# w_down read as float32 by every down stage instead of through a bf16 copy in DRAM

## The chip, the cores and the metric

The kernel runs on all 8 cores of one Trainium2 chip. Each core works on 2048 of the 16384 tokens, with all of the weights, and the cores exchange nothing. The metric is device time in microseconds (us) of the slowest core.

Of a core this text uses PE (TensorE, the matrix multiplier; PEld is its weight load), DVE (VectorE), ACT (ScalarE), POOL (GpSimd) and SP (SyncE). In this kernel POOL and SP compute nearly nothing: they issue transfers. POOL issues those that change the type from float32 to bf16 on the way, and all weight loads; SP issues those that keep the type. Both queues are served by the same 16 DMA engines of the core.

## The reference

One layer of a residual block. What matters here is its second half and the size of its weights (D_MODEL 2048, D_FF 5632):

```python
x = x + rms_norm(mix_out, ln_mix_post[l])

# ---- channel mixing: SwiGLU ----
hf = rms_norm(x, ln_ffn_pre[l])
g = jnp.einsum("bsd,df->bsf", hf, w_gate[l])
up = jnp.einsum("bsd,df->bsf", hf, w_up[l])
ff = jnp.einsum("bsf,fd->bsd", jax.nn.silu(g) * up, w_down[l])
x = x + rms_norm(ff, ln_ffn_post[l])
```

Ahead of it stands token mixing: an input projection (w_in), a short convolution and a pooling group, and an output projection (w_out). All inputs are float32. w_down is 5632 x 2048, 46.14 MB as float32, 23.07 MB as bf16.

## The kernel before, in words

**Tiles and passes.** A core's 2048 tokens are 4 tiles of 512 (t = 0 to 3). They are worked in two passes, p = 0 (tiles 0 and 1) and p = 1 (tiles 2 and 3); `par` is the tile within the pass. Activations lie transposed, channels on the 128 partitions. A pass is a fixed sequence of stages: `mix_pair` (input projection and mixers, weights "in"), `out_tile` twice ("out"), `std_pairs` twice and `gu_fast` ("gu", gate and up), `dn_tile(0)` and `dn_tile(1)` ("dn", down). The SwiGLU product of both tiles stays in SBUF in F0 and F1.

**Weights.** All weights stream through five slots of SBUF, `units[0..4]`, 128 x 4096 bf16 each. The list `stages` holds in order what is loaded, `slot_of` the slot of each entry. `emit_load` issues a load on POOL's queue; `pump` issues every load whose slot is free, and `done` (called when PE's matmuls of a unit have been emitted) frees the slot. So up to five loads are out at a time, and each waits for PE to be finished with the slot's earlier unit. In `gu_fast` slot 4 holds sums of weights and four slots are left for loads.

A down stage of one tile is 8 steps `c2` of 256 output channels each. A step uses three units: 16, 16 and 12 of the 44 row blocks of w_down (4096, 4096 and 3072 columns of a slot), for 32, 32 and 24 matmuls of 128x512. There are four down stages (two passes, two tiles), and each of them reads all of w_down.

**Copies in DRAM.** `convert` issues, on POOL's queue, a transfer from DRAM to DRAM that casts float32 to bf16; it rotates over four semaphores cv0 to cv3, and a fifth one waits for the first. `conv_out` makes a bf16 copy of w_out during the first mix, `conv_dn` one of w_down (`wd_bf`, 32 pieces, one at each of the first 32 groups of `gu_fast` of pass 0), and `conv_gu` one of the first six gate and up units (at steps 0 to 5 of `dn_tile(0)` of pass 0). A load from a copy reads bf16; a load from an input ("in", most of "gu") reads float32 and casts on its way into the slot.

**Work beside the matmuls in pass 0.** `side_g(n)` is called at the end of each group n of `gu_fast`. It prepares the statistics of tiles 2 and 3: `load_chunk` loads one 128x512 float32 piece of x into `Tt[7]` on SP's queue, one group later `act_square` squares it on ACT, and `stat_mm` adds the squares up on PE one group later still. There is one buffer for the piece, so the next load waits until the square has read it. In `dn_tile(0)` of pass 0, `side_d0` loads two such pieces of tile 2 a step, in `dn_tile(1)` `side_d1` loads those of tile 3, and both scale them on DVE into XG, the input of pass 1. `dn_tile(1)` of either pass also reloads x1 of the two tiles (8 transfers of 512 KB each) and stores the finished tile (8 of 512 KB).

**Order.** The program is written out by hand, engine by engine, each in order. ACT and DVE empty PSUM between these side jobs: an ACT instruction that waits for a piece of x holds back the ACT copies queued behind it, and PE waits for these in `gu_fast` (line 446 is the copy, line 449 the square, line 452 the DVE adds, line 455 the DVE scaling, line 420 nearly all matmuls, line 460 the statistics matmul, line 364 the unit load, line 389 `convert`, line 517 `load_chunk`).

Of the kernel before, what the change touches and what calls it, by code (L numbers as in the profile page):

```python
# [6 lines left out]
BF16 = mybir.dt.bfloat16  # L7
# [127 lines left out]
def build_program():  # L135
    nc = bass.Bass("TRN2", target_bir_lowering=False)
# [7 lines left out]
    w_dn_d = nc.dram_tensor("wst_dn", [8, 128, 11264], F32, kind="ExternalInput").ap()  # L144
    yT = nc.dram_tensor("yT", [NTILE, 128, KC, TT], F32, kind="ExternalOutput").ap()
    wo_bf = nc.dram_tensor("wo_bf", [8, 128, 4096], BF16, kind="Internal").ap()
    wd_bf = nc.dram_tensor("wd_bf", [8, 128, 11264], BF16, kind="Internal").ap()
    gu_bf = nc.dram_tensor("gu_bf", [2 * STD_P, 128, 4096], BF16, kind="Internal").ap()
    x1d = nc.dram_tensor("x1d", [2, 128, KC, TT], F32, kind="Internal").ap()
    rsd = nc.dram_tensor("rsd", [2, 128, TT], F32, kind="Internal").ap()  # L150
# [8 lines left out]
    with ExitStack() as es:  # L159
# [24 lines left out]
        def next_bank(hold=False):  # L184
            for _ in range(9):
                b = rr["bank"]
                rr["bank"] = (b + 1) % 8
                if b not in held:
                    break
            else:  # L190
                raise RuntimeError("no free bank")
            if hold:
                held.add(b)
            return P.alloc("ps", b)
# [17 lines left out]
        def next_sq(lo=0):  # L212
            i = rr["sq"]
            if i < lo:
                i = lo
            rr["sq"] = (i + 1) % NSQ
            return P.alloc("sq", i)

        def sqv(q):
            t = Tt[7 + q.i // 2][:].bitcast(BF16)  # L220
            return t[:, (q.i % 2) * TT:(q.i % 2 + 1) * TT]
# [43 lines left out]
        def Kx(k, where=0):  # L265
            _, n, b = xsb(where)
            return [(n, b + 2 * k), (n, b + 1 + 2 * k)]
# [38 lines left out]
        def KU(s):  # L306
            return [("U", s, n) for n in range(4)]
# [32 lines left out]
        def emit_load(n):  # L340
            st = stages[n]
            s = slot_of[n]
            size = 4096
            reads = []
            if st[0] == "in":
                src = w_in_d[2 * st[1] + st[2]]
            elif st[0] == "out":
                src = wo_bf[st[1]]
                reads = [("wo", st[1])]
            elif st[0] == "gu":  # L350
                if st[2] and st[1] < 2 * STD_P:
                    src = gu_bf[st[1]]
                    reads = [("gb", st[1])]
                else:
                    src = w_gu_d[st[1]]
            else:
                size = 4096 if st[2] < 2 else 3072
                src = wd_bf[st[1]][:, st[2] * 4096:st[2] * 4096 + size]
                reads = [("wd", st[1], i) for i in range(4)]
            after = Kx(9) if n == 0 else Kx(13) if n < 4 else []  # L360
            b = 2048 if size == 4096 else 1024
            dst = units[s][:, 0:size].rearrange("p (a b) -> p a b", b=b)
            src = src.rearrange("p (a b) -> p a b", b=b)
            P.dma("pool", lambda e: e.dma_start(out=dst, in_=src).then_inc(sems[f"u{s}"], 16),  # L364
                  f"u{s}", reads=reads, writes=KU(s), after=after)

        def pump():
            while st_state["load"] < len(stages):
                n = st_state["load"]
                if prev_of[n] is not None and prev_of[n] not in finished:  # L370
                    return
                emit_load(n)
                st_state["load"] = n + 1
# [12 lines left out]
        def convert(dst, src, key):  # L386
            i = rr["cv"]
            rr["cv"] = (i + 1) % 4
            P.dma("pool", lambda e: e.dma_start(out=dst, in_=src).then_inc(sems[f"cv{i}"], 16),
                  f"cv{i}", writes=[("cv", i), key])  # L390

        def conv_out(u):
            convert(wo_bf[u].rearrange("p (a b) -> p a b", b=2048), w_out_d[u].rearrange("p (a b) -> p a b", b=2048),
                    ("wo", u))

        def conv_dn(c, i):
            convert(wd_bf[c][:, i * 2816:(i + 1) * 2816].rearrange("p (a b) -> p a b", b=1408),
                    w_dn_d[c][:, i * 2816:(i + 1) * 2816].rearrange("p (a b) -> p a b", b=1408), ("wd", c, i))

        def conv_gu(u):  # L400
            convert(gu_bf[u].rearrange("p (a b) -> p a b", b=2048), w_gu_d[u].rearrange("p (a b) -> p a b", b=2048),
# [46 lines left out]
        def act_square(out, in_, reads, writes):  # L448
            P.op("act", lambda e: e.activation(out=out, in_=in_, func=AF.Square), reads=reads, writes=writes)  # L449
# [9 lines left out]
        def stat_mm(bank, q, first, last_):  # L459
            P.op("pe", lambda e: e.matmul(banks[bank.i][:], lhsT=ones[:], rhs=sqv(q), start=first, stop=last_),  # L460
                 reads=[q, "ones"], writes=[bank])
# [52 lines left out]
        def load_chunk(t, kc, i):  # L514
            h = P.alloc("t", i)
            extra = [("sq", 0), ("sq", 1)] if i == 7 else []
            P.dma("sp", lambda e: e.dma_start(out=Tt[i][:], in_=xt[t][:, kc, :]).then_inc(sems[f"st{i}"], 16),
                  f"st{i}", writes=[h] + extra)
            return h
# [599 lines left out]
        for p in range(2):  # L1119
# [59 lines left out]
            def side_g(n):  # L1179
                if p != 0:  # L1180
                    return
                if n < 32:
                    conv_dn(n // 4, n % 4)
                if 1 <= n < 33:
                    q = next_sq(2)
                    act_square(sqv(q), Tt[7][:], [xs_state["h"], ("sq", 0), ("sq", 1)], [q])
                    xs_state["sq"].append(q)
                if 2 <= n < 34:
                    tp, kc = divmod(n - 2, KC)
                    if kc == 0:  # L1190
                        xs_state["b"] = next_bank(hold=True)
                    stat_mm(xs_state["b"], xs_state["sq"].pop(0), kc == 0, kc == KC - 1)
                    if kc == KC - 1:
                        xs_norm(tp)
                if n < 32:
                    xs_state["h"] = load_chunk(2 + n // KC, n % KC, 7)

            def xs_norm(tp):
                b = xs_state["b"]
                h = P.alloc("t", 7)  # L1200
                P.op("act", lambda e: e.activation(out=Tt[7][:], in_=banks[b.i][:], func=AF.Ln, scale=1.0 / D, bias=EPS),
                     reads=[b], writes=[h, ("sq", 0), ("sq", 1)])
                P.op("act", lambda e: e.activation(out=Tt[7][:], in_=Tt[7][:], func=AF.Exp, scale=-0.5),
                     reads=[h], writes=[h, ("sq", 0), ("sq", 1)])
                release(b)
                P.dma("sp", lambda e: e.dma_start(out=rsd[tp], in_=Tt[7][:]).then_inc(sems[f"rs{tp}"], 16), f"rs{tp}",
                      reads=[h, ("sq", 0), ("sq", 1)], writes=[("rsd", tp)])
            finished.discard("sums")
            gu_fast(side_g)

            def side_d0(c2):
# [135 lines left out]
```

## Time and profile before

| what | us |
|---|---|
| device time, median of 3 runs | 2570.09 (2565.49 to 2571.55) |
| span of the profiled execution, slowest core (core 0) | 2580.6 |
| spans of the 8 cores | 2549.4 to 2580.6 |
| PE busy on core 0 | 2465.8 (96%) |
| DVE, ACT, POOL busy | 1064.1, 640.3, 163.6 |

Of the profiled execution only its span is told; it is 10.5 us longer than the median of the three timed runs. The profile's slices of 64.5 us show two things at once: PE busy and the clock that PE was granted, and how busy the 16 DMA engines were. A DMA share of 1.0 means that in this stretch some packet was under way on every engine all the time. The profile counts the bytes of a transfer as they are written: a unit of 128x4096 is 1024 KB also where 2048 KB of float32 are read for it. Bytes that cross the DRAM are therefore worked out from the kind of transfer: twice the counted ones for a load that casts, three times for a cast from DRAM to DRAM (float32 read, bf16 written).

### The profile page before, as it was taken

How to read it: one execution, taken by the hardware profiler on the slowest of the kernel's cores; microseconds unless marked ns; L12 is line 12 of the kernel's file. 1: busy time of each engine (PE TensorE's matmuls, PEld its weight loads, DVE VectorE, ACT ScalarE, POOL GpSimd, SP SyncE). 2: the span in 40 equal slices, each digit the busy share in tenths (PEclk: the TensorE clock that was granted, in tenths of full speed). 3: DMA queues.
4: the chain of work that ended last, by engine and by line, in shares of the span. 5: the costliest groups of instructions: out<-in, count | busy, mean ns of one | idle time of the engine just before them, and what ended most of it. 6: DMA issues, size and time to landing. Idle time of an engine off the chain costs nothing.

```text
span 2580.6 us, 31635 instructions; the slowest of 8 cores (2549.4 to 2580.6 us)
## 1 busy us (share of the span) xinstructions
PE 2465.8 (96%) x11348; PEld 1112.6 (43%) x11576; DVE 1064.1 (41%) x1613; ACT 640.3 (25%) x1188; POOL 163.6 (6%) x312
## 2 busy tenths in 40 slices
PE   5999999999988999999999999999999999999995
PEld 2444444444433434444444444444444444444442
DVE  4545446444433444112225553474544544300213
ACT  2333334122222222111113333441222222111110
POOL 0000000000000000110000000000000000000000
PEclk8999999999998999999999999999999999999998
DMA  9779367999997993998874634655445445344762
GB/s 216 163 106 132 131 218 173 172 144 149 149 149 127 150 148 87 255 220 280 278 167 98 164 66 165 227 197 129 83 85 95 82 85 95 107 153 159 251 231 95
DMA packets 75769, 398.63 MB, mean 154 GB/s; under 512 B 8352, under 2 KB 10656, under 8 KB 45984
## 3 DMA queue, kind: packets, MB, share of 16 engines
q0 software_dynamic: 44800, 303.06, 56.8%
q1 hardware_dynamic: 30816, 93.55, 11.5%
q8 instruction: 94, 1.54, 0.2%
q14 instruction: 59, 0.48, 0.1%
HBM read 527.12 MB, written 71.83 MB: 232 GB/s over the span
## 4 chain that ended last, share of the span: by engine, by line
PE 80%; DMA 13%; DVE 3%; issue 2%; ACT 1%; SPq 0%; DVEq 0%; ACTq 0%
PE bank L420 79%; DMA tt<-xt 11%; DMA F<-xt 2%; DVE XG L455 2%; ACT tt L449 1%; PE bank L460 1%; DMA rsd<-tt 1%; PE bank L835 1%; PE bank L412 0%; DVE unit L452 0%; DVE XG L452 0%; DVE F L455 0%; SPq L502 0%; ACT tt L437 0%; ACT tt L434 0%
## 5 line engine op out<-in xcount | busy, mean ns | idle before, releaser
L420 PE MATMUL bank<-XG,unit 128*128 128x512 bf16 x7544 | 1706.7, 384 | 45.9 <-ACT tt L446 33.1
L420 PEld LDWEIGHTS bank<-XG,unit 128*128 128x128 bf16 x7696 | 758.6, 99 | 972.2 <-issue 126.3
L420 PE MATMUL bank<-F,unit 128*128 128x512 bf16 x3011 | 675.9, 383 | 3.5
L420 PEld LDWEIGHTS bank<-F,unit 128*128 128x128 bf16 x3072 | 302.9, 99 | 370.4 <-issue 33.1
L452 DVE TENSOR_TENSOR tt<-tt 128x512 f32<-128x512 f32 (+1 forms) x120 | 82.9, 691 | 539.7 <-ACT tt L449 538.7
L452 DVE TENSOR_TENSOR bank<-bank,tt 128x512 f32<-128x512 f32 x152 | 106.3, 699 | 408.3 <-PE bank L420 402.5
L449 ACT ACTIVATE tt<-bank 128x512 bf16<-128x512 f32 (+1 forms) x160 | 95.0, 596 | 623.8 <-PE bank L420 573.2
L446 ACT ACTIVATE tt<-bank 128x512 f32<-128x512 f32 x228 | 134.1, 595 | 371.7 <-PE bank L420 370.6
L452 DVE TENSOR_TENSOR unit<-unit 128x1024 bf16<-128x1024 bf16 x304 | 196.1, 686 | 13.5 <-DMA unit<-wst_gu 3.1
L452 DVE TENSOR_TENSOR F<-bank,tt 128x512 bf16<-128x512 f32 x138 | 95.2, 691 | 119.7 <-PE bank L420 98.8
L364 POOL DMA_DIRECT2D unit<-wst_gu x88 | 46.6, 530 | 983.6 <-PE bank L420 907.3
L984 ACT ACTIVATE tt<-bank 128x512 f32<-128x512 f32 x114 | 67.8, 597 | 155.7 <-DVE bank L452 120.4
L364 POOL DMA_DIRECT2D unit<-wd_bf x96 | 50.8, 530 | 589.5 <-PE bank L420 556.7
L455 DVE SCALAR_TENSOR_TENSOR F<-F,constsb,tt 128x512 f32<-128x512 f32 (+1 forms) x88 | 64.5, 745 | 35.2 <-ACT tt L437 35.2
L455 DVE SCALAR_TENSOR_TENSOR XG<-XG,constsb,tt 128x512 f32<-128x512 f32 (+1 forms) x88 | 61.9, 744 | 31.2 <-ACT tt L437 30.8
L452 DVE TENSOR_TENSOR tt<-bank,tt 128x512 f32<-128x512 f32 x76 | 52.5, 691 | 42.3 <-PE bank L420 42.2
L460 PE MATMUL bank<-tt,ones 128*128 128x512 bf16 x126 | 45.2, 425 | 19.7 <-ACT tt L449 11.2
L644 DVE TENSOR_TENSOR F<-F,bank 128x512 f32<-128x512 f32 x32 | 22.0, 687 | 101.1 <-PE bank L420 98.6
L446 ACT ACTIVATE F<-bank 128x512 f32<-128x512 f32 x104 | 61.6, 593 | 2.8 <-PE bank L420 2.8
L449 ACT ACTIVATE tt<-tt 128x512 bf16<-128x512 f32 x32 | 20.1, 628 | 160.2 <-DMA tt<-xt 160.2
L609 ACT ACTIVATE F<-bank 128x512 f32<-128x512 f32 (+1 forms) x72 | 39.4, 548 | 77.1 <-PE bank L420 54.8
L455 DVE SCALAR_TENSOR_TENSOR XG<-F,constsb,tt 128x512 bf16<-128x512 f32 x80 | 54.5, 744 | 4.7 <-ACT tt L437 4.7
(67 smaller groups left out, 820.1 us busy)
## 6 DMA issues: line engine op xcount, KB each, us to landing
unit<-wst_gu POOLq DMA_DIRECT2D x88, 1024.0 KB, 10.2
unit<-wd_bf POOLq DMA_DIRECT2D x64, 1024.0 KB, 7.8
unit<-wst_in POOLq DMA_DIRECT2D x32, 1024.0 KB, 10.2
unit<-wo_bf POOLq DMA_DIRECT2D x32, 1024.0 KB, 5.2
unit<-wd_bf POOLq DMA_DIRECT2D x32, 768.0 KB, 7.2
wd_bf<-wst_dn POOLq DMA_DIRECT2D x32, 704.0 KB, 23.0
F<-xt SPq DMA_DIRECT2D x32, 512.0 KB, 9.6
tt<-xt SPq DMA_DIRECT2D x64, 256.0 KB, 13.0
```

Of the source, the lines that this page charges most:

```text
L364: P.dma("pool", lambda e: e.dma_start(out=dst, in_=src).then_inc(sems[f"u{s}"], 16), f"u{s}", reads=reads, writes=KU(s), after=after)
L420: inst = e.matmul(out, lhsT=pairs[n][0], rhs=pairs[n][1], start=(start and n == 0), stop=(stop and n == nk - 1), skip_group_check=lax)
L446: P.op("act", lambda e: e.activation(out=out, in_=in_, func=AF.Copy), reads=reads, writes=writes)
L449: P.op("act", lambda e: e.activation(out=out, in_=in_, func=AF.Square), reads=reads, writes=writes)
L452: P.op("dve", lambda e: e.tensor_tensor(out=out, in0=in0, in1=in1, op=op), reads=reads, writes=writes)
L455: P.op("dve", lambda e: e.scalar_tensor_tensor(out=out, in0=in0, scalar=cst(c), in1=in1, op0=ALU.mult, op1=ALU.mult), reads=list(reads) + ...
L460: P.op("pe", lambda e: e.matmul(banks[bank.i][:], lhsT=ones[:], rhs=sqv(q), start=first, stop=last_), reads=[q, "ones"], writes=[bank])
L609: OP("act", lambda e: e.activation(out=out, in_=in_, func=AF.Copy), reads, writes)
L644: OP("dve", lambda e: e.tensor_tensor(out=y, in0=pp, in1=banks[bB.i][:], op=ALU.mult), reads=hp + [bB], writes=hy)
L835: P.op("pe", lambda e: e.matmul(banks[self.sb.i][:], lhsT=ones[:], rhs=self.sqbuf(i), start=(i == 0), stop=(i == KC - 1)), reads=[self.q[i ...
L984: P.op("act", lambda e: e.activation(out=Tt[h.i][:], in_=banks[bank.i][:], func=AF.Silu), reads=[bank], writes=[h])
```

## The change

The DRAM tensor `wd_bf`, the function `conv_dn` and its 32 calls in `side_g` go. `emit_load` takes every down unit from the input `w_dn_d`, with the cast in the transfer; sizes, slots and order of the loads stay. With the copy goes the load's dependence on it (`reads`).

```diff
     wo_bf = nc.dram_tensor("wo_bf", [8, 128, 4096], BF16, kind="Internal").ap()
-    wd_bf = nc.dram_tensor("wd_bf", [8, 128, 11264], BF16, kind="Internal").ap()
     gu_bf = nc.dram_tensor("gu_bf", [2 * STD_P, 128, 4096], BF16, kind="Internal").ap()
...
             else:
                 size = 4096 if st[2] < 2 else 3072
-                src = wd_bf[st[1]][:, st[2] * 4096:st[2] * 4096 + size]
-                reads = [("wd", st[1], i) for i in range(4)]
+                src = w_dn_d[st[1]][:, st[2] * 4096:st[2] * 4096 + size]
...
-        def conv_dn(c, i):
-            convert(wd_bf[c][:, i * 2816:(i + 1) * 2816].rearrange("p (a b) -> p a b", b=1408),
-                    w_dn_d[c][:, i * 2816:(i + 1) * 2816].rearrange("p (a b) -> p a b", b=1408), ("wd", c, i))
-
...
             def side_g(n):
                 if p != 0:
                     return
-                if n < 32:
-                    conv_dn(n // 4, n % 4)
                 if 1 <= n < 33:
```

Only POOL's queue has other instructions; PE, DVE, ACT and SP have the same ones in the same order. POOL in `gu_fast` of pass 0, at the end of the 32 groups and over into the first down units, before (u0 to u4 are the slots' semaphores, cv0 to cv3 those of `convert`; unit<-wst_gu is a gate or up unit):

```order
L364 DMA unit<-wst_gu 128x4096 [waits dve,pe,u3]
L389 DMA wd_bf<-wst_dn 128x2816 [waits cv2]
L364 DMA unit<-wst_gu 128x4096 [waits dve,pe,u0]
L389 DMA wd_bf<-wst_dn 128x2816 [waits cv3]
L364 DMA unit<-wst_gu 128x4096 [waits dve,pe,u1]
L364 DMA unit<-wst_gu 128x4096 [waits dve,pe,u2]
L364 DMA unit<-wst_gu 128x4096 [waits dve,pe,u3]
L364 DMA unit<-wd_bf 128x4096 [waits dve,pe]
L364 DMA unit<-wd_bf 128x4096 [waits u0]
```

The same place with the change:

```order
L362 DMA unit<-wst_gu 128x4096 [waits dve,pe,u3]
L362 DMA unit<-wst_gu 128x4096 [waits dve,pe,u0]
L362 DMA unit<-wst_gu 128x4096 [waits dve,pe,u1]
L362 DMA unit<-wst_gu 128x4096 [waits dve,pe,u2]
L362 DMA unit<-wst_gu 128x4096 [waits dve,pe,u3]
L362 DMA unit<-wst_dn 128x4096 [waits dve,pe]
L362 DMA unit<-wst_dn 128x4096 [waits u0]
```

The casts from DRAM to DRAM between the unit loads are gone, and with them their waits for cv0 to cv3; the first down units stand at the same place and read another tensor. POOL in `dn_tile(0)` of pass 0, steps 0 to 2, before (gu_bf<-wst_gu is `conv_gu`):

```order
L364 DMA unit<-wd_bf 128x4096 [waits u1,pe]
L389 DMA gu_bf<-wst_gu 32x16384 [waits cv0]
L364 DMA unit<-wd_bf 128x3072 [waits u2,pe]
L364 DMA unit<-wd_bf 128x4096 [waits u3,pe]
L364 DMA unit<-wd_bf 128x4096 [waits u4,pe]
L389 DMA gu_bf<-wst_gu 32x16384 [waits cv1]
L364 DMA unit<-wd_bf 128x3072 [waits u0,pe]
```

And with the change:

```order
L362 DMA unit<-wst_dn 128x4096 [waits u1,pe]
L387 DMA gu_bf<-wst_gu 32x16384
L362 DMA unit<-wst_dn 128x3072 [waits u2,pe]
L362 DMA unit<-wst_dn 128x4096 [waits u3,pe]
L362 DMA unit<-wst_dn 128x4096 [waits u4,pe]
L387 DMA gu_bf<-wst_gu 32x16384
L362 DMA unit<-wst_dn 128x3072 [waits u0,pe]
```

The order is the same one; what one unit load reads has doubled, and the first four `conv_gu` wait for no earlier `convert` any more.

## Rows read from the trace of the kernel before

**Rows 1.** The page's first lines: the span of core 0, busy time by engine.

```profile
span 2580.6 us, 31635 instructions; the slowest of 8 cores (2549.4 to 2580.6 us)
PE 2465.8 (96%) x11348; PEld 1112.6 (43%) x11576; DVE 1064.1 (41%) x1613; ACT 640.3 (25%) x1188; POOL 163.6 (6%) x312
```

**Rows 2.** Stretches: length, busy by engine, clock, DMA share, GB/s written.

```profile
472.00:1027.00 555.00, 517.58 (x2282) 230.32 (x2328) 239.31 (x352) 138.60 (x236) 40.02 (x76) 0.96 0.90 138
1744.00:2242.00 498.00, 493.73 (x2251) 224.49 (x2297) 239.42 (x352) 117.66 (x196) 23.24 (x44) 1.00 0.48 87
1022.00:1188.00 166.00, 164.21 (x750) 74.67 (x764) 26.77 (x38) 17.51 (x33) 18.40 (x35) 1.00 0.96 246
1188.00:1335.00 147.00, 146.28 (x664) 66.28 (x675) 41.35 (x62) 18.79 (x33) 13.08 (x24) 0.99 0.86 255
2236.00:2402.00 166.00, 164.21 (x749) 74.67 (x764) 15.24 (x22) 17.96 (x33) 15.31 (x29) 1.00 0.52 177
2402.00:2555.00 153.00, 150.83 (x664) 67.30 (x675) 30.56 (x47) 19.88 (x35) 10.04 (x19) 0.96 0.56 193
```

**Rows 3.** PE in order of time: start, length, work, [idle before, releaser].

```profile
782.78 9.44 PE L420 MATMUL bank<-XG,unit 128*128 128x512 bf16 x32 [12.96 <-ACT tt L446]
...
1029.24 159.02 PE L420 MATMUL bank<-F,unit 128*128 128x512 bf16 x721
...
1188.31 146.60 PE L420 MATMUL bank<-F,unit 128*128 128x512 bf16 x659
...
1341.66 0.38 PE L460 MATMUL bank<-tt,ones 128*128 128x512 bf16 x1
...
2243.80 159.05 PE L420 MATMUL bank<-F,unit 128*128 128x512 bf16 x721
...
2402.93 150.61 PE L420 MATMUL bank<-F,unit 128*128 128x512 bf16 x659
```

**Rows 4.** Chain of waits within 600 to 700 us: start, length, what.

```profile
by line: DMA tt<-xt 103.0%; ACT tt L449 4.5%; issue 0.8%; ACTq L125 0.1%; SPq L125 0.1%
...
639.81 11.32 DMA tt<-xt
...
651.21 0.64 ACT tt L449
...
651.92 13.39 DMA tt<-xt
```

**Rows 5.** Four stretches with the DMA engines fully busy, columns as above.

```profile
484.00:516.00 32.00, 31.84 (x147) 14.43 (x148) 13.87 (x12) 3.65 (x7) 2.68 (x6) 1.00 0.99 167
600.00:700.00 100.00, 96.14 (x432) 43.02 (x439) 45.61 (x69) 25.68 (x46) 8.41 (x16) 0.98 1.01 149
1070.00:1150.00 80.00, 79.63 (x365) 36.32 (x371) 12.03 (x17) 8.69 (x16) 8.44 (x16) 1.00 0.99 227
1250.00:1300.00 50.00, 49.74 (x228) 22.63 (x232) 10.78 (x16) 6.51 (x12) 5.16 (x9) 1.00 1.00 308
```

**Rows 6.** Transfers issued from 1022 to 1335 us: count, KB each, median us to landing.

```profile
unit<-wd_bf POOLq DMA_DIRECT2D x32, 1024.0 KB, 10.8
unit<-wd_bf POOLq DMA_DIRECT2D x16, 768.0 KB, 10.1
tt<-xt SPq DMA_DIRECT2D x32, 256.0 KB, 14.4
F<-x1d SPq DMA_DIRECT2D x16, 512.0 KB, 14.3
gu_bf<-wst_gu POOLq DMA_DIRECT2D x6, 1024.0 KB, 18.6
yT<-F SPq DMA_DIRECT2D x8, 512.0 KB, 4.0
tt<-rsd SPq DMA_DIRECT2D x2, 256.0 KB, 10.4
F<-pool_w POOLq DMA_DIRECT2D x1, 512.0 KB, 22.9
```

**Rows 7.** One x piece in a quiet moment: to landing, min/median/max.

```profile
DMA to landing us min/median/max: 2.7/2.7/2.7
```

## Prediction

> **What bounds the kernel now.** I read the page's first lines, then busy time by stretches, then PE in order of time at the edges of the stages, the chain of waits inside one stretch, and last the transfers. PE is busy for 96% of the span [rows 1], so a change can win only where PE idles or is slow, and loses wherever it makes PE wait. The stretches tell where that is [rows 2]. `gu_fast` of pass 0 (472 to 1027) takes 555 us with PE idle for 37 of them and a clock of 0.96; the same stage of pass 1 (1744 to 2242) takes 498 us with PE idle for 4 and a clock of 1.00. Between them the DMA share falls from 0.90 to 0.48. The four down stages (1022 to 1335, 2236 to 2555) are bound by PE: it is idle for only 2 of their 313 us in pass 0, although the DMA engines there are at 0.96 and 0.86.
>
> The chain of waits between 600 and 700 us is nothing but the pieces of x, one after the other [rows 4]: a piece needs 11 to 13 us to land, ACT squares it in 0.64 us, and the next load is issued. A piece that meets little traffic takes 2.7 us [rows 7]. So `gu_fast` of pass 0 runs at the pace of a small transfer on crowded DMA engines; ACT waits for the piece, and PE for the copies queued behind it on ACT (12.96 us at one place [rows 3]).
>
> **What the DMA engines can do.** Four stretches have a share of 0.99 or more [rows 5]. The GB/s there count written bytes; the bytes that cross the DRAM are more. From 484 to 516 there are float32 unit loads almost alone: 2 x 167 = 334 GB/s. From 600 to 700 a group moves one unit load (2.10 MB read), one piece of wd_bf (1.44 read, 0.72 written) and one piece of x (0.26): 4.52 MB for 2.03 counted, and 149 x 4.52/2.03 = 332. From 1070 to 1150 a down step moves 2.88 MB of bf16 weights, one `conv_gu` (3.15) and two pieces of x (0.52): 6.55 for 4.46 counted, and 227 x 1.47 = 334. From 1250 to 1300, with reloads of x1 on SP, 308 and some 10 for the float32 side of pool_w: 318. Four mixes, one ceiling: 318 to 334 GB/s a core; I take 330. Where the engines are not full, the quotient is higher: 87 x 2 / 0.48 = 362 in `gu_fast` of pass 1 [rows 2]; that is the other bound of the rate.
>
> The Trainium skill ("HBM Reference", Specifications (TRN2)) says that the two cores of a pair share one memory, about 358 GB/s each when both stream, and about 425 for a core alone. The rows agree that there is a ceiling near the first of these, and lie 7 to 11% below it; all 8 cores stream at once here. By the page's 358 the sum below would be some 30 us smaller (an estimate), and still slower than before.
>
> **The change part by part.**
>
> *The 32 casts of w_down go.* POOL issues 32 fewer transfers; POOL is busy for 6% [rows 1], so the issue itself is worth nothing. The engines lose 32 x 2.16 = 69 MB. What is left in a group is 2.10 + 0.26 = 2.36 MB, 7.2 us at 330 GB/s, in a group that lasts 498/38 = 13.1 us in pass 1. The x piece, at 11 to 13 us the pacemaker, then has to land in less than about 12 us on engines that are half idle, and it does. What is late next is PE itself, as in pass 1. The stage should take 498 us and the 32 statistics matmuls that pass 1 lacks, at 0.22 us each (159.02/721 [rows 3]): 505. Gain 555 - 505 = 50 us. Bounds: only the idle time goes, 37; all of the difference to pass 1, 57.
>
> *The down loads double.* A stage reads 46.14 MB in place of 23.07. Down stages of pass 0, first load to last: 2 x 46.14 = 92.3 MB of weights; beside them [rows 6] 6 `conv_gu` x 3.15 = 18.9, 32 pieces of x x 0.26 = 8.4, 16 reloads x 0.52 = 8.4, 8 stores = 4.2, rsd 0.5, pool_w 1.0. Together 133.7 MB; before it was 87.6, 265 us at 330 GB/s and thus inside PE's 313. Now it is 405 us. The loads start at 1022, when PE frees the slots, and the queue never empties: by steps, c2 = 0 to 5 of the first tile need 5.77 + 3.15 + 0.52 = 9.44 MB, 28.6 us, for 19.9 us of PE work (159/8), and later steps 17.5 us for the loads alone with reloads and stores on top. Five slots hold 27 us of PE work at most, which is spent in the first three steps. So the engines bound both tiles. With 2 us to the first byte and 5.3 us for the 24 matmuls of the last unit, PE ends at 1022 + 2 + 405 + 5 = 1434, where it ended at 1335: +99. Some of the last bytes are pieces of x and not weights, but the statistics matmul that follows 7 us behind the stage (1341.66 [rows 3]) waits for the DVE adds queued behind them, so that at most these 7 us come back. I take +95. Bounds: 362 GB/s gives 369 in place of 405, +59 by the same steps; 318 gives 420, +110.
>
> PE will then wait for a unit some 4 us at a time, and idle stretches lower its clock: 32 matmuls took 9.44 us after the idle 12.96, and 7 us at full clock (32 x 0.22) [rows 3]. Even at a clock of 0.86 the 306 us of matmuls need 356, less than 405; I cost it at nothing, because PE waits for the loads anyway.
>
> *Down stages of pass 1.* No `conv_gu` and no x pieces. First tile: 46.14/330 = 140 us for 159 us of PE: hidden, but for a first unit that lands 1 to 2 us later. Precedent: from 484 to 516, one float32 unit in 7 us of PE time (32 x 0.22), nearly the same load, and PE is busy for 31.8 of 32 us [rows 5]. Second tile: 46.14 and two reloads and the stores, 12.6, make 58.7 MB, 178 us for 151 us of PE [rows 3]; the lead in the slots (four units, 23 us of DMA) covers nearly all. I take +6 for both, bounds 0 and +25.
>
> *The dropped dependence* (`reads`) frees nothing: the first down load waits for PE's and DVE's release of its slot before and after.
>
> **Sum.** -50 + 95 + 6 = +51. The terms are differences on the slowest core's trace; its span of 2580.6 lies 10.5 above the median of the runs, and I put the difference on the median: 2570.1 + 51 = 2621 us.
>
> **The rivals.**
>
> *A. The down loads keep up, and the kernel is faster.* The bytes grow in stages that have idle DMA time by the share in pass 1 (0.52, 0.56 [rows 2]), and if the ceiling is one of queue mix and not of bytes, plain reads in long rows could run quicker. From 378 GB/s on (133.7 MB in 354 us, PE late by 44) pass 0 costs less than the casts gave. At 400 GB/s the down stages cost 334 + 7 - 313 - 4 = +24: 2570 - 50 + 24 = 2544. Against it: the stretch with float32 unit loads almost alone is one of the four, and it shows 334. 6%. (By the same page of the Trainium skill, 425 GB/s alone, this would happen if the neighbour core were out of step; in pass 0 both read without pause, and no row shows such a rate.)
>
> *B. The ceiling is 362.* Then +59 in pass 0 and +3 in pass 1: 2570 - 50 + 62 = 2582. For it: the quotient in the quiet stretch; against it: a share below 1 overstates the rate, since engines overlap less there. 14%.
>
> *C. The ceiling is 318 and pass 1 is bound too.* SP's transfers beside the loads gave the lowest of the four rates, and both second tiles have them. +110 and, in pass 1, (2 x 46.14 + 12.6)/318 = 330 us against 313, +13: 2570 - 50 + 123 = 2643. 12%.
>
> *D. The casts were not what crowded the pieces of x*, and half of the gain does not come: a piece queues behind unit loads alone and still takes 12 us. 2570 - 25 + 101 = 2646. Against it: the same engines are at a share of 0.48 in pass 1 with these unit loads. 6%.
>
> **How the numbers follow.** Forecast 62%, its own range 2600 to 2640. With B, C and D taken in, 2588 to 2654 leaves out A, the low part of B and a tail of stalls that add up. Under 0.3% (8 us) a measurement of this kernel can't be told from no change. Faster: A and a little of what lies between A and B, 0.07; within 0.3%: 0.04; slower: 0.89.
>
> **What would show it.** `gu_fast` of pass 0 at about 505 us with a DMA share near 0.55, pieces of x landing in under 9 us, and a chain there that runs over PE; if it stays over 530, the first term is wrong. The down stages of pass 0 at about 405 us with a share of 0.98 or more and some 90 us in which PE waits for unit<-wst_dn; float32 units landing 20 us and more after their issue. If PE stays busy there, the ceiling is wrong. Pass 1: the first tile unchanged at 159 us with a share near 0.9, the second up to 10 us longer.

## The result, and the profile after

The changed kernel is slower: 2662.0 us median against 2570.8, ratio 1.0362 (1.0344 to 1.0379), some 92 us. The forecast was 2621 with a range up to 2654, so the sign is right and the size is not: four fifths of what was expected came on top (41 us on 51). All times of kernels below are given as ratios to the kernel before, with the 95% interval; a few executions of every kernel are disturbed on one die or both, and the ratios leave these out.

The page's first lines after, from core 1, the slowest, to be held against [rows 1]:

```profile
span 2661.5 us, 31799 instructions; the slowest of 8 cores (2640.4 to 2661.5 us)
PE 2464.5 (93%) x11576; PEld 1106.6 (42%) x11576; DVE 1063.5 (40%) x1613; ACT 643.5 (24%) x1188; POOL 146.7 (6%) x280
```

PE is as busy as before, and the span is longer by 81 us: in sum the loss is PE waiting. The same stretches as in [rows 2], columns as there; the third and fourth are the two down stages of pass 0, the fifth what follows them, the last two the down stages of pass 1:

```profile
463.00:972.00 509.00, 504.60 (x2329) 227.80 (x2327) 239.22 (x353) 141.40 (x236) 23.22 (x44) 1.00 0.64 106
972.00:1200.00 228.00, 175.43 (x745) 74.64 (x745) 22.81 (x33) 17.37 (x32) 16.33 (x31) 0.89 1.01 166
1200.00:1385.00 185.00, 150.87 (x675) 65.99 (x675) 34.51 (x52) 18.81 (x34) 13.05 (x24) 0.94 1.02 200
1385.00:1415.00 30.00, 7.48 (x33) 3.20 (x32) 7.67 (x11) 1.19 (x3) 0.53 (x1) 0.66 0.70 148
2309.00:2473.00 164.00, 161.57 (x742) 72.69 (x740) 11.35 (x17) 17.37 (x32) 13.22 (x25) 0.99 0.97 166
2473.00:2635.00 162.00, 148.67 (x676) 65.59 (x674) 30.01 (x46) 19.17 (x34) 10.04 (x19) 0.99 0.94 192
```

`gu_fast` of pass 0 takes 509 us where it took 555, with PE idle for 4. The down stages of pass 0 take 413 us, and behind them stands a stretch that had no counterpart before: 30 us in which PE works for 7.5. The down stages of pass 1 run from 2312.94 to 2634.41 by the rows of PE below, 321.5 us behind a wait of 2.43, where they took 309.7 [rows 3].

In `gu_fast` the chain of waits between 600 and 700 us, all pieces of x in [rows 4], is now PE, and a piece lands in 3.7 to 8.6 us where it took 11 to 14:

```profile
by line: PE bank L414 98.4%; PE bank L454 1.7%
```

```profile
DMA to landing us min/median/max: 3.7/6.3/8.6
```

PE in order of time (as [rows 3]) shows where it waits in pass 0: some 6 to 9 us once a step in the first tile from its third step on, 1 to 3 us for every second unit or so in the second, there once 18.93, and 22.52 at the statistics matmul behind the stage (line 454, 460 before):

```profile
976.09 7.07 PE L414 MATMUL bank<-F,unit 128*128 128x512 bf16 x32 [2.17 <-DMA unit<-wst_dn]
...
1126.41 21.85 PE L414 MATMUL bank<-F,unit 128*128 128x512 bf16 x88 [7.61 <-DMA unit<-wst_dn]
...
1339.41 45.37 PE L414 MATMUL bank<-F,unit 128*128 128x512 bf16 x200 [18.93 <-DMA unit<-wst_dn]
...
1414.20 0.59 PE L454 MATMUL bank<-tt,ones 128*128 128x512 bf16 x1 [22.52 <-DVE tt L446]
...
2312.94 160.66 PE L414 MATMUL bank<-F,unit 128*128 128x512 bf16 x736 [2.43 <-DMA unit<-wst_dn]
...
2613.89 20.52 PE L414 MATMUL bank<-F,unit 128*128 128x512 bf16 x88 [3.58 <-DMA unit<-wst_dn]
```

The last two rows are the start of the first down stage of pass 1 and the end of the second. Before, the matmul of line 454 had no wait at all [rows 3]. DVE in the same place (line 449 scales a piece of x, line 446 adds up squares) shows what it waited for:

```profile
1382.36 0.75 DVE L449 SCALAR_TENSOR_TENSOR XG<-tt,constsb 128x512 bf16<-128x512 f32 x1 [6.09 <-DMA tt<-xt]
1389.04 0.75 DVE L449 SCALAR_TENSOR_TENSOR XG<-tt,constsb 128x512 bf16<-128x512 f32 x1 [5.92 <-DMA tt<-xt]
1395.40 0.75 DVE L449 SCALAR_TENSOR_TENSOR XG<-tt,constsb 128x512 bf16<-128x512 f32 x1 [5.61 <-DMA tt<-xt]
1402.58 0.75 DVE L449 SCALAR_TENSOR_TENSOR XG<-tt,constsb 128x512 bf16<-128x512 f32 x1 [6.44 <-DMA tt<-xt]
1403.25 0.69 DVE L446 TENSOR_TENSOR tt<-tt 128x512 f32<-128x512 f32 x1
1404.11 0.69 DVE L446 TENSOR_TENSOR tt<-tt 128x512 f32<-128x512 f32 x1 [0.17 <-DVE tt L446]
...
1410.40 2.08 DVE L449 SCALAR_TENSOR_TENSOR XG<-tt,constsb 128x512 bf16<-128x512 f32 x3 [1.52 <-DMA tt<-xt]
1412.40 0.68 DVE L446 TENSOR_TENSOR tt<-tt 128x512 f32<-128x512 f32 x1
```

PE finished the last down matmul at 1385, and the pieces of x came in one per 6 to 7 us until 1403 and the last four by 1411. The transfers issued from 972 to 1385 (count, KB each, median us to landing, as [rows 6]) hold the ones that kept them back: four units of the next stage's input weights, unit<-wst_in, and a fifth just after.

```profile
unit<-wst_dn POOLq DMA_DIRECT2D x29, 1024.0 KB, 33.8
...
tt<-xt SPq DMA_DIRECT2D x29, 256.0 KB, 22.8
...
unit<-wst_in POOLq DMA_DIRECT2D x4, 1024.0 KB, 24.1
```

### The profile page after: what moved, and what is told of

Same layout as the page of the kernel before. It is cut to its first block, busy times and chain, and to the rows that moved or that the text cites. A ratio compares the mean times of both kernels' runs of the same rounds, so it can differ in the third digit from the quotient of the medians.

```text
span 2661.5 us, 31799 instructions; the slowest of 8 cores (2640.4 to 2661.5 us)
## 1 busy us (share of the span) xinstructions
PE 2464.5 (93%) x11576; PEld 1106.6 (42%) x11576; DVE 1063.5 (40%) x1613; ACT 643.5 (24%) x1188; POOL 146.7 (6%) x280
## 4 chain that ended last, share of the span: by engine, by line
PE 75%; DMA 20%; DVE 3%; issue 1%; ACT 0%; SPq 0%; DVEq 0%; POOL 0%; ACTq 0%; POOLq 0%
PE bank L414 74%; DMA unit<-wst_dn 12%; DMA tt<-xt 4%; DMA F<-xt 2%; DVE XG L449 2%; DMA yT<-F 1%; PE bank L454 1%; DMA unit<-wst_gu 1%; PE bank L829 1%; DVE unit L446 0%; DVE XG L446 0%; SPq L496 0%; PE bank L406 0%; DVE F L446 0%; DVE F L449 0%
## 5 line engine op out<-in xcount | busy, mean ns | idle before, releaser
L414 PE MATMUL bank<-XG,unit 128*128 128x512 bf16 x7696 | 1689.7, 380 | 6.4 <-DMA unit<-wst_gu 2.5
L414 PE MATMUL bank<-F,unit 128*128 128x512 bf16 x3072 | 693.1, 386 | 101.8 <-DMA unit<-wst_dn 98.7
L449 DVE SCALAR_TENSOR_TENSOR XG<-tt,constsb 128x512 bf16<-128x512 f32 x32 | 23.5, 750 | 186.0 <-DMA tt<-xt 186.0
L362 POOL DMA_DIRECT2D unit<-wst_dn x96 | 50.9, 531 | 700.5 <-PE bank L414 643.6
## 6 DMA issues: line engine op xcount, KB each, us to landing
tt<-xt SPq DMA_DIRECT2D x64, 256.0 KB, 10.5
```

What stands on the lines that cost most here:

```text
L414: inst = e.matmul(out, lhsT=pairs[n][0], rhs=pairs[n][1], start=(start and n == 0), stop=(stop and n == nk - 1), skip_group_check=lax)
L449: P.op("dve", lambda e: e.scalar_tensor_tensor(out=out, in0=in0, scalar=cst(c), in1=in1, op0=ALU.mult, op1=ALU.mult), reads=list(reads) + ...
```

## The experiments

The theory after the result had three parts: the casts' going is worth what was forecast; the down stages move bytes at a fixed rate; and the loss behind the stage comes from the next stage's input units, which the byte sum had left out. Each was tried by itself.

**Only the casts go.** The changed kernel with bf16 down loads, taken from rows of w_out's copy, so that the down product is that of other weights:

```diff
-                src = w_dn_d[st[1]][:, st[2] * 4096:st[2] * 4096 + size]
+                src = wo_bf[st[1]][:, 0:size]
+                reads = [("wo", st[1])]
```

> The casts of w_down go, but every down load stays a bf16 load (of rows of w_out's copy, so the down product is not the reference's). Theory (crowded DMA engines made the pieces of x the pace of gu_fast): gu_fast of pass 0 falls from 548-558 us to 509-513 as in the changed kernel, the down stages stay at 304-310 us in both passes, total 2570 - 44 = about 2526. Rival (part of the 44 us has to do with how down loads or the later stages run, or the gain comes from elsewhere): gu_fast above 525, total 2545 or more.

Ratio 0.9786 (0.9742 to 0.9830), 55 us faster than before. Its stretches on the slowest core (`gu_fast` and down stages of pass 0, the same of pass 1):

```profile
464.00:975.00 511.00, 505.81 (x2335) 228.42 (x2333) 239.59 (x352) 141.41 (x236) 23.20 (x44) 1.00 0.57 109
977.00:1281.00 304.00, 304.00 (x1410) 137.85 (x1409) 64.12 (x94) 37.25 (x67) 29.45 (x55) 1.00 0.94 250
1682.00:2182.00 500.00, 497.94 (x2306) 225.40 (x2307) 240.22 (x353) 117.68 (x196) 23.24 (x44) 1.00 0.51 89
2182.00:2486.00 304.00, 304.00 (x1410) 137.72 (x1408) 41.08 (x62) 36.16 (x65) 23.25 (x44) 1.00 0.56 189
```

`gu_fast` is where the changed kernel has it, and the down stages are PE-bound in both passes. The stage gives 44 of the 55 us. The other stretches do not give the rest: on cores 4 to 7 of the profiled execution of before, at a mean granted clock of 0.984 to 0.985, each pair of down stages takes the same 304 us as here. What differs is how far the cores lie apart, and the time is that of the slowest: in the executions that the ratio counts, the fastest core spans 2544.2 to 2554.4 us before and 2508.5 to 2509.0 here, the slowest 2561.9 to 2583.7 and 2513.3 to 2516.8. Why the cores lie closer together is open. So the changed kernel pays for its float32 loads about 1.0362 - 0.9786 = 0.0576, 148 us, of which 55 come back.

**Only the loads change.** The kernel before with float32 down loads, its casts kept and read by nobody:

```diff
-                src = wd_bf[st[1]][:, st[2] * 4096:st[2] * 4096 + size]
-                reads = [("wd", st[1], i) for i in range(4)]
+                src = w_dn_d[st[1]][:, st[2] * 4096:st[2] * 4096 + size]
```

> The casts of w_down stay (their copy is read by nobody), the down loads read float32. Theory (two separate terms that add up): gu_fast of pass 0 stays at about 554 us, down stages of pass 0 at 397-409 us with a wait of about 29 us behind them, pass 1 about 320; total 2570 + 98 + 23 + 13 = about 2704. Rival (the two parts trade with each other, e.g. the DMA engines are still behind from the casts or the lead at the start of the down stages matters): total under 2690 or over 2720.

Ratio 1.0531 (1.0484 to 1.0578), about 2707 us. The stretches of pass 0 (`gu_fast`, the down stages, what follows):

```profile
465.00:1024.00 559.00, 515.61 (x2337) 229.13 (x2336) 240.61 (x354) 138.66 (x236) 40.55 (x77) 0.97 0.91 139
1024.00:1427.00 403.00, 328.31 (x1409) 141.25 (x1410) 55.93 (x83) 36.16 (x65) 28.86 (x54) 0.91 1.01 184
1427.00:1457.00 30.00, 7.44 (x35) 3.22 (x33) 7.68 (x11) 1.09 (x2) 0.53 (x1) 0.68 0.75 157
```

A slow `gu_fast`, slow down stages and the 30 us behind them: +0.0531 with casts and +0.0576 without, the same within the intervals. As far as these tell, the two parts of the change don't touch each other.

**Fewer bytes beside the loads.** The changed kernel without `conv_gu`; the units concerned are read as float32 in pass 1:

```diff
-                if st[2] and st[1] < 2 * STD_P:
-                    src = gu_bf[st[1]]
-                    reads = [("gb", st[1])]
-                else:
-                    src = w_gu_d[st[1]]
+                src = w_gu_d[st[1]]
...
-                if c2 < 2 * STD_P:
-                    conv_gu(c2)
```

> The changed kernel without the six conv_gu casts in the first down stage; the first six gate and up units of pass 1 are read as float32. Theory (the down stages of pass 0 move bytes at about 324 GB/s and nothing else limits them): 18.9 MB less is 58 us less there, down stages of pass 0 at about 345 us; gate and up of pass 1 at most 5 us longer; total 2662 - 55 = about 2607. Rival (each float32 unit load costs its own time, whatever stands beside it, or the SP transfers are the limit): under 25 us less, total over 2635.

Ratio 1.0130 (1.0084 to 1.0177), 60 us less than the changed kernel. The down stages of pass 0 on one core:

```profile
979.00:1322.00 343.00, 310.27 (x1381) 137.71 (x1408) 53.49 (x79) 35.06 (x63) 25.74 (x48) 0.96 1.02 196
```

343 us, and the forecast from bytes alone was 345. The wait behind the stage stayed, at 24.53 us:

```profile
1353.78 0.58 PE L450 MATMUL bank<-tt,ones 128*128 128x512 bf16 x1 [24.53 <-DVE tt L442]
```

That the bytes of the stage shrink by 18.9 MB and this wait does not says that it is no part of the stage's sum.

**The wait behind the stage, first try.** The changed kernel with the last step's adds ahead of its side work:

```diff
                 pend = [(2 * c2, bb[0]), (2 * c2 + 1, bb[1])]
+                if c2 == 7:
+                    for x in pend:
+                        evac_ff(par, acc, *x)
+                    pend = []
                 side(c2)
```

> The changed kernel with the last step's PSUM emptied (ACT squares and copies, DVE adds) ahead of that step's side work, in every down stage, so that the statistics matmul after the stage no longer waits behind DVE's scaling of the last four pieces of x. Theory (the 22 us that PE idles there are DVE's order behind pieces of x that land late): PE's wait at that matmul falls from 22 us to under 3; DVE is still held by the pieces, so some 5 us come back at the next statistics; total 2662 - 17 = about 2645. Rival (PE would wait there for the first input units or for banks anyway): under 5 us gained.

Ratio 1.0337 (1.0307 to 1.0367): 6 us less than the changed kernel where 17 were expected, and that lies within the intervals. PE's wait is shorter on every core, 13.7 to 18.8 us where it was 21.3 to 23.6; on one of them:

```profile
1403.00 0.59 PE L454 MATMUL bank<-tt,ones 128*128 128x512 bf16 x1 [15.64 <-DVE tt L446]
```

The expectation had overlooked what the DVE rows of the changed kernel above show: the adds of the step before (1403.25, 1404.11) stand behind pieces that are late already, and only the last four pieces, 1404 to 1414, were stepped over. Order on DVE is a smaller part of the wait.

**The wait behind the stage, second try.** The changed kernel with three of the five input units held until the last piece of x is scaled:

```diff
+        def held_back(n):
+            return n > 100 and stages[n][0] == "in" and stages[n][1] in (1, 2)
...
+                if held_back(n) and "xg1" not in finished:
+                    return
...
+                    if c2 == 7:
+                        done("xg1")
```

> The changed kernel with three of the five input units of pass 1 that are loaded at the end of the last down stage of pass 0 held back until DVE has scaled the last piece of x. Theory (these float32 units, 10.5 MB, share the DMA engines with the last pieces of x and so delay them by up to 32 us): without three of them, 6.3 MB, the pieces land up to 19 us earlier, PE's wait of 22 us behind the stage falls to about 5, total 2662 - 15 = about 2647, with nothing given back, since these units are needed 29 us later. Rival (the pieces are late for their own chain of load, scale, next load, and the units don't matter): wait stays above 18 us, total within 4 us of 2662.

Ratio 1.0300 (1.0256 to 1.0345), 16 us less than the changed kernel; 15 were expected. PE's wait:

```profile
1391.06 0.59 PE L459 MATMUL bank<-tt,ones 128*128 128x512 bf16 x1 [6.35 <-DVE tt L451]
```

22.5 us have become 6.35 (over the eight cores, 21.3 to 23.6 have become 4.1 to 6.8). The units come later, and PE misses them on two cores only, for about 1 us. The input units are the cause of most of the wait, shown by taking three of the five away.

**A version between the two.** Half of w_down copied to bf16 (16 casts, one at every second group), every second step of a down stage read from the copy and the others as float32, no `conv_gu`:

```diff
+                src = (w_dn_d if st[1] % 2 else wd_bf)[st[1]][:, st[2] * 4096:st[2] * 4096 + size]
...
+                if n < 32 and n % 2 == 0:
+                    conv_dn(2 * (n // 8), n // 2 % 4)
```

> w_down copied to bf16 for every second step only (16 casts, one at every second group of gu_fast), the other steps read float32; no conv_gu. Theory (byte budget at 324 GB/s): gu_fast of pass 0 needs 3.4 MB a group, 10.6 us of 12.3, so it stays at about 510-515; down stages of pass 0 move 91.7 MB, 283 us, less than PE's 305, so they stay PE-bound; total about 2570 - 44 + 3 = 2529, faster than both kernels. Rival (a float32 down load costs PE time even where the average fits, since two or three float32 units follow each other): down stages of pass 0 at 325 us or more, total 2550 or more.

Ratio 0.9912 (0.9880 to 0.9944): faster than both kernels, by 23 us where 41 were expected. What is missing is two stops in and behind the second tile of pass 0, here on one core:

```profile
1248.30 46.08 PE L416 MATMUL bank<-F,unit 128*128 128x512 bf16 x196 [10.78 <-DMA unit<-wst_dn]
...
1313.06 0.59 PE L456 MATMUL bank<-tt,ones 128*128 128x512 bf16 x1 [11.77 <-DVE tt L448]
```

The down stages of pass 1 are PE-bound again, on the same core:

```profile
2214.00:2518.00 304.00, 302.52 (x1382) 137.75 (x1408) 41.04 (x62) 36.15 (x65) 23.26 (x44) 1.00 0.76 189
```

In pass 0 the mean over the stage fits too, 283 us of DMA for 305 of PE. The reading then was that the burst of reloads and pieces of x from step 3 of the second tile on does not fit into the lead of four units; the next run tries that.

The trace has a nearer cause for the first stop: the load of pool_w, 512 KB in 1024 short rows, goes out on POOL's queue, and the down unit issued behind it lands 36.0 us later, at 1248.2, when PE starts again:

```profile
1205.78 0.91 POOL L494 DMA_DIRECT2D F<-pool_w  x1
1212.16 0.54 POOL L360 DMA_DIRECT2D unit<-wst_dn  x1 [5.47 <-PE bank L416]
```

```profile
unit<-wst_dn POOLq DMA_DIRECT2D x1, 768.0 KB, 36.0
...
F<-pool_w POOLq DMA_DIRECT2D x1, 512.0 KB, 35.9
```

No run moves that load, so it is not shown that the stop would go with it. It stands at the same place in the three versions that follow.

**The copied half elsewhere.** The same with steps 4 to 7 copied, where that burst is (`st[1] < 4` in place of `st[1] % 2`, and `conv_dn(4 + n // 8, n // 2 % 4)`):

> As e7_half_copy, but the copied half is steps 4 to 7 of each down stage, where the reloads and the pieces of x stand, in place of every second step. Same bytes in all. Theory (what matters is the bytes in each stretch against what the slots have in hand): steps 0 to 3 with float32 need 24 us of DMA for 20 of PE in the second tile and eat the lead built in the first, steps 4 to 7 need 15; PE's 11 us stop in the second tile goes and the wait behind the stage halves; total 2547 - 14 = about 2533. Rival (only the total counts): 2547 again.

Ratio 0.9942 (0.9917 to 0.9968): no better, the intervals overlap. The stop is smaller and others come in its place at the start of the stage, where all units are float32 now:

```profile
1002.14 7.07 PE L416 MATMUL bank<-F,unit 128*128 128x512 bf16 x32 [2.61 <-DMA unit<-wst_dn]
...
1273.28 45.01 PE L416 MATMUL bank<-F,unit 128*128 128x512 bf16 x200 [4.40 <-DMA unit<-wd_bf]
```

The theory of lead and burst is not borne out as a way to a better time; that the total alone counts isn't shown by this either.

**Both halves with the hold.** The hold of three input units added to each:

> e8_half_copy_late_steps with three of the five next input units held until the last piece of x was scaled, as in e5_hold_input_units. Theory: what is left of the wait behind the stage goes, total about 2522, some 10 us less than e8, near the 2515 of the kernel without casts and with bf16 loads. Rival (in a stage that is no longer short of bytes the hold gains nothing): within 4 us of e8.

> e7_half_copy (every second step copied) with three of the five next input units held until the last piece of x was scaled. Theory (the input units delay the last pieces here too): PE's wait of 12 to 17 us behind the stage falls to under 2, total 2547 - 10 = about 2537, ratio to the kernel before about 0.987. Rival (the pieces are late by their own chain here): within 4 us of e7.

Ratios 0.9887 (0.9853 to 0.9920) and 0.9884 (0.9831 to 0.9937), about 2541 us, the fastest versions with the whole computation. PE in the second one, behind the stage: no wait is left there, the stop within the stage is.

```profile
1250.79 45.45 PE L421 MATMUL bank<-F,unit 128*128 128x512 bf16 x196 [12.46 <-DMA unit<-wst_dn]
...
1302.97 0.38 PE L461 MATMUL bank<-tt,ones 128*128 128x512 bf16 x1
```

The gain over the halves without the hold is 0.55% and 0.28%; the intervals overlap, those of the first by a hair. The fastest core, which the ratio does not see, shows the second gain clearly: it spans 2517.4 to 2519.6 us in all six executions with the hold and 2531.8 to 2538.5 in all seven without it.

## Why the prediction was right in sign and wrong in size

*Right: what bounds `gu_fast`.* The stage fell to 509 us for a forecast of 505, its chain is PE's, and the pieces land in half the time; that the casts alone do it is shown by the kernel with bf16 loads (ratio 0.9786). The term of -50 measured -46 in the stage and -55 in the kernel's time. Rival D is out.

*Right: the ceiling of the DMA engines.* From 972 to 1385 the share is 1.01 and 1.02, and the two rows count 228 x 166 + 185 x 200 = 74.8 thousand GB/s x us, 74.8 MB. The stage's 133.7 MB are 74.4 as the profile counts them, so 134.4 MB were moved in 413 us: 325 GB/s, for 330 assumed. POOL's first down load was issued at 966.45 and PE ended the stage at 1384.8 (1339.41 + 45.37), 418 us later, where the forecast's 2 + 405 + 5 made 412 (no row shows the 2 us to the first byte as such; the 2.7 us of [rows 7] less 0.8 for 0.26 MB at 330 GB/s leave 1.9, an estimate):

```profile
966.45 2.11 POOL L362 DMA_DIRECT2D unit<-wst_dn  x4 [37.40 <-PE bank L414]
```

Taking 18.9 MB away gave 60 us back (58 by bytes). Rivals A and B are out: 413 us at full share can't be had at 362 GB/s. The way to the 362, rate divided by share, gives no ceiling: in `gu_fast` of pass 0 after the change it makes about 300 (twice the 44.36 MB written from float32 on POOL's queue and 9.01 on SP's, in 509 us at a share of 0.64). PE's granted clock, 0.89 and 0.94 in the two stretches, was no limit, as forecast: PE is busy for 326 of the 413 us. The Trainium skill's figure ("HBM Reference", Specifications (TRN2)), about 358 GB/s a core with both of a pair streaming, lies 10% above it.

*Wrong: the step after that sum.* It reads: "Some of the last bytes are pieces of x and not weights, but the statistics matmul that follows 7 us behind the stage waits for the DVE adds queued behind them, so that at most these 7 us come back. I take +95." It saw the right wait and treated it as one that could only save. The sum behind it ended with the stage's own transfers, though the five slots go to the next stage while the last down units are still worked on: five float32 units, 5 x 2.10 = 10.5 MB, 32 us at 330 GB/s, which run beside the last pieces of x and not behind them. The matmul waits for these pieces: +22.5 us. The stage itself, 409 us from 976.09 and 2.2 of wait ahead of it, is 107 longer than the 304 of the kernel with bf16 loads, so nothing came back there. The sum was made from [rows 6], and these leave out a line that the same view of the kernel before has, the first four of the five units:

```profile
unit<-wst_in POOLq DMA_DIRECT2D x4, 1024.0 KB, 10.4
```

The hold of three units took 16 us off; that settles it for most of the wait.

*Mis-sized: pass 1.* Forecast +6, bounds 0 to +25; 323.9 us with the wait ahead of them, on the slowest core, against the 309.7 of [rows 3], +14, and against the 304 of the kernel with bf16 loads, +20. The first unit is late by 2.43 us, and the second tile takes 161 us where it took 151. The lead of four slots was counted as covering 23 of 27 us (178 less 151), as if all of it were there at the start and could be used to the last byte. The mechanism, bytes of reloads and stores in the second tile, was named; that with half of the down weights in bf16 PE does not wait there at all was seen in the profile of that kernel.

Added up, with the kernel with bf16 loads as the step between: -55 + 107 + 22.5 + 20 = +94.5, for 92 measured; the rows are those of one execution's slowest core each. Rival C named the right places (pass 1 too) for the wrong reason, a lower ceiling.

## What to carry to other kernels

A copy in DRAM in a smaller type is a transfer of bytes from one stage to another: compare, for the stage that gets them, all bytes that cross the DRAM with PE's time, before the cast is dropped. When a stage is bound by its transfers, its sum doesn't end at its own last weight: whatever the slots load next, and whatever small transfer somebody waits for just behind the stage, belongs in it. And a prefetch that fills free slots at once can be the wrong thing when the queue is full; holding it until the last awaited transfer has landed cost PE about 1 us on two of the eight cores here and gave 16 us.

## What the runs showed of the hardware that was not expected

A small transfer gets one turn for each turn of a large one. While PE waited (1382 to 1408), a piece of x of 256 KB landed every 5.6 to 7.2 us by the DVE rows; a float32 unit at 334 GB/s takes 2.10 MB / 334 = 6.3 us. A piece has an eighth of the unit's bytes and the same 128 rows, and takes as long; in a quiet moment it took 2.7 us [rows 7]. The packets of the two queues show it directly; from 1382 to 1398 as many went through POOL's (q0, the units) as through SP's (q1, the pieces; packets, MB, share):

```profile
q0 software_dynamic: 339, 2.49, 88.0%
q1 hardware_dynamic: 335, 0.61, 14.9%
```

The Trainium skill ("DMA: Bandwidth & Descriptors", Queues, rings and completion order) says that an engine goes round its queues packet by packet; the trace agrees, with one row of a piece for one row of a unit. By that rule pieces in fewer, longer rows would land sooner beside such loads; no run here tried that.

The weights lose by it where their own queue holds short rows. From 1308 to 1320 the rows of pool_w pass through POOL's queue (572 of its packets have 512 bytes to 2 KB) beside the reloads of x1 on SP's, and the units hardly move; PE's stop of 18.93 us follows.

```profile
DMA packets 1213, 2.64 MB, mean 220 GB/s; under 512 B 77, under 2 KB 649, under 8 KB 1195
q1 hardware_dynamic: 609, 2.17, 69.8%
q0 software_dynamic: 604, 0.47, 30.3%
```

In the changed kernel the DMA engines are full all the while, so this stop is part of the 413 us and not added to them.
